# Sums of squares of the norms in four 32-partition groups, joined by two products

## The chip, the cores and the metric

The program runs on the 8 cores of one Trainium2 chip, each with its own data and the same instructions; no core waits for another. Engines of a core: PE (TensorE, matrix products, results in eight PSUM banks `pd0` to `pd7` of 128 x 512 floats), DVE (VectorE), ACT (ScalarE), POOL (GpSimd) and SP (SyncE, which here issues DMAs). Each engine works through its own instructions in order, and they meet by semaphores. The metric is the time of one execution on the slowest core, in microseconds (us).

## The reference

One decoder layer on a prompt of 2048 tokens and 16 short sequences of 8 tokens per core, width 1024. `_rms` stands in front of each of its three parts and at the end.

```python
def _rms(x, w):
    xf = x.astype(jnp.float32)
    out = xf * lax.rsqrt(jnp.mean(xf * xf, axis=-1, keepdims=True) + EPS) * w.astype(jnp.float32)
    return out.astype(x.dtype)

x = x + 0.5 * _swiglu(_rms(x, g_ffn1), w_ffn1_in, w_ffn1_out)
mix, new_state = _mixer(_rms(x, g_mix), ...)
x = x + mix
x = x + 0.5 * _swiglu(_rms(x, g_ffn2), w_ffn2_in, w_ffn2_out)
# after the layer: y = _rms(x, g_final)
```

`_mixer` projects, runs a state-space recurrence and a gated linear attention over chunks of tokens, and projects back.

## The kernel before

A core holds its 2176 tokens as `xT`, features on partitions: eight blocks (kc) of 128 features by tokens. Tokens are cut into two halves h: half 0 has two tiles of 512, half 1 three of 384 (the last one splits into two of 192 at the very end). A half goes through the first FFN, the projections and the output projection, then the second FFN; half 0's recurrence runs between half 1's first FFN and projections, half 1's between half 0's output projection and second FFN.

The order of all this is written out by hand as one list of units (`make_order`), and each engine walks the same list and does its part of each unit. So a unit's place sets its place in every queue. Units that matter here: `FA`/`FU` (gate and up product of 128 FFN columns, 8 products each; ACT does Tanh of the gate, DVE multiplies twice), `FB` (down product, 5 or 6 products, DVE adds to `xT`), `WO` (output projection, 8 products, DVE adds to `xT`), `TM`, `XB`, `QK`, `GD`, `GK` (projections), `y` (the recurrence's first products, which read `b_xdt`; unit `xd` makes that on DVE) and `WL` (POOL issues a weight load).

A norm (j, h, ti), with j = 0, 1, 2 for the three in the layer, is: `NS`, ACT squares eight blocks of `xT` into bf16; `N1`, PE multiplies them with the 128 x 128 ones matrix `onesb` and adds up in one bank, so that every partition has the sum, then ACT makes `rstd` by Ln and Exp (`rsqrt`, L1222) and for two or three blocks multiplies by the gain into a buffer; `N2`, eight multiplies into `X` (`b_xn`), most on DVE, those two or three on POOL. The norm at the end is `YS`, `Y1`, `Y2`, with the result stored by SP. There are 15 and 6 of them. `rstd` is a single 512-column buffer. `weave` mixes one list evenly into another; `ahead` puts the squares `gap` units earlier. The eight banks are dealt in turn, four of them while a recurrence runs (between the units `FOUR` and `EIGHT`). `AX`, just behind `N1` of the norm (1,0,0), is a small Exp on ACT with a multiply by -1 behind it on DVE.

On the engines' side, L934 is PE's `mm`, L1198 ACT's `act`, L1455 and L1452 DVE's `stt` and `tt`, L1717 POOL's.

Of the kernel before, what the change touches and what calls it, by code (L numbers as in the profile page):

```python
# [274 lines left out]
def proj_units(h, norms, nxt):  # L275
# [24 lines left out]
    for k in range(n + 3):  # L300
# [26 lines left out]
    return out + nxt[2:6] + late[:1] + nxt[6:10] + nxt[11:] + late[1:]  # L327
# [85 lines left out]
def make_order():  # L413
# [17 lines left out]
    fin = lambda h, ti: [("YS", h, ti), ("Y1", h, ti)] + [("Y2", h, ti, kc) for kc in range(8)]  # L431
# [6 lines left out]
    o += u[:k] + weave(u[k:n], fins) + u[n:]  # L438
# [38 lines left out]
class Plan:  # L477
# [3 lines left out]
    def __init__(self, order):  # L481
# [22 lines left out]
        def psum(i, until):  # L504
# [3 lines left out]
            turn_b += 1  # L508
            i["bank"], i["bank_free"] = b, held[b]
            held[b] = until  # L510

        def take(i, kind, ring, until):
# [15 lines left out]
            last[b] = until  # L528

# [10 lines left out]
        for u in order:  # L540
# [21 lines left out]
            elif k in ("N1", "Y1"):  # L562
                i["rstd"], rread = rread, {}
                i["sq"] = self.at[("NS" if k == "N1" else "YS",) + u[1:]]["ac"]
                psum(i, ("ac", c["ac"] + 1))
                c["pe"] += 1
                c["ac"] += 2
                i["pooled"] = {}
                kcs, bufs = pooled(*u[1:]) if k == "N1" else pooled_end(*u[1:])
                for n, kc in enumerate(kcs):  # L570
                    take(i, "gb" if k == "N1" else "ob", bufs, ("gx", c["gx"] + 1 + n))
                    c["ac"] += 1
                    i["pooled"][kc] = i["gb" if k == "N1" else "ob"][-1] + (c["ac"],)
                if k == "Y1":
                    y1pe = c["pe"]
            elif k == "N2":
                j, h, ti, kc = u[1:]
                i["rs"] = self.at[("N1", j, h, ti)]["ac"] + 2
# [1504 lines left out]
```

## Time and profile before

| | us |
|---|---|
| median of 3 runs (1430.92 to 1449.63) | 1431.29 |
| the profiled execution | 1428.85 |
| its span on core 1, the slowest | 1427.3 |
| spans of the other cores | 1418.6 to 1427.1 |
| PE busy in the span | 1357.3 |
| DVE, ACT, POOL busy | 861.6, 539.1, 383.3 |

The span goes from the first to the last instruction of a core. Busy time is the time in which an engine had at least one instruction running; for PE, products overlap in their pipelines, so that a busy PE can still be slower than it might be.

### The profile page before, as it was taken

The numbers are of one execution on the slowest core, as the hardware profiler recorded it, in microseconds if no ns is written. First come the engines' busy times: TensorE is split into PE (matmuls) and PEld (weight loads), VectorE is DVE, ScalarE is ACT, GpSimd is POOL, SyncE is SP. The second block draws the span as 40 slices with busy tenths as digits, with TensorE's granted clock in tenths as the row PEclk, the third lists the DMA queues.
The fourth block names the chain that finished last, engine by engine and source line by source line (L and its number), as shares of the span: only waits on it lengthen the run. The fifth ranks groups of instructions, "written<-read, shape, count | busy, mean of one in ns | idle before, by whom it ended". The sixth has DMA issues, their size and how long they took to land.

```text
span 1427.3 us, 25319 instructions; the slowest of 8 cores (1418.6 to 1427.3 us)
## 1 busy us (share of the span) xinstructions
PE 1357.3 (95%) x7789; PEld 721.6 (51%) x7789; DVE 861.6 (60%) x1613; ACT 539.1 (38%) x1263; POOL 383.3 (27%) x512
## 2 busy tenths in 40 slices
PE   4999999899989999999889998999999999999996
PEld 1344444344456566665445444444454565665664
DVE  1444454456678766776855656767677554454656
ACT  2301001567643234335667654243333432203025
POOL 0010010110334454443610434545444220000002
PEclk9999999899999999999999999999999999999998
DMA  8863543375688866563456863766663433634523
GB/s 192 214 101 61 82 65 64 66 155 135 171 196 229 205 121 123 127 131 90 93 150 154 189 144 59 172 127 123 149 136 65 78 69 55 115 65 88 113 58 133
DMA packets 107953, 173.60 MB, mean 122 GB/s; under 512 B 26392, under 2 KB 63280, under 8 KB 107824
## 3 DMA queue, kind: packets, MB, share of 16 engines
q0 software_dynamic: 26784, 86.16, 37.0%
q1 hardware_dynamic: 81040, 85.84, 19.6%
q8 instruction: 67, 1.10, 0.3%
q14 instruction: 62, 0.51, 0.1%
HBM read 219.95 MB, written 38.16 MB: 181 GB/s over the span
## 4 chain that ended last, share of the span: by engine, by line
PE 79%; DVE 7%; issue 4%; ACT 4%; DMA 4%; POOL 1%; SPq 1%; DVEq 0%; ACTq 0%; POOLq 0%
PE pd L934 78%; DMA b_x<-xT 2%; DVE b_xn L1455 2%; ACT b_buf L1198 1%; DVE b_buf L1455 1%; DMA b_ST<-st_ssd 1%; ACT L1198 1%; DVE b_x L1455 1%; DMA zg_t<-b_buf 1%; DVE b_gT L1452 0%; DVE b_xdt L1452 0%; ACT b_rstd L1198 0%; PE pd L1145 0%; SPq L1984 0%; DVE b_gT L1455 0%
## 5 line engine op out<-in xcount | busy, mean ns | idle before, releaser
L934 PE MATMUL pd<-b_xn,b_ring 128*128 128x384 bf16 (+2 forms) x4040 | 779.3, 351 | 22.8 <-DVE b_xn L1455 15.7
L934 PEld LDWEIGHTS pd<-b_xn,b_ring 128*128 128x128 bf16 (+1 forms) x4040 | 393.5, 98 | 378.9 <-issue 49.9
L934 PE MATMUL pd<-b_gT,b_ring 128*128 128x384 bf16 (+2 forms) x1800 | 336.9, 346 | 1.4 <-DVE b_x L1455 0.7
L1198 ACT ACTIVATE b_buf<-pd 128x384 f32<-128x384 f32 (+1 forms) x268 | 143.3, 538 | 492.1 <-PE pd L934 457.6
L1455 DVE SCALAR_TENSOR_TENSOR b_buf<-b_buf,pd 128x384 f32<-128x384 f32 (+1 forms) x220 | 133.5, 607 | 286.1 <-ACT b_buf L1198 285.9
L1727 POOL DMA_DIRECT2D b_ring<-wst x186 | 104.3, 561 | 678.9 <-PE pd L934 637.4
L934 PEld LDWEIGHTS pd<-b_gT,b_ring 128*128 128x128 bf16 x1800 | 174.4, 99 | 148.9 <-issue 6.1
L1455 DVE SCALAR_TENSOR_TENSOR b_x<-pd,b_x 128x384 f32<-128x384 f32 (+2 forms) x328 | 190.6, 596 | 73.5 <-PE pd L934 72.3
L1452 DVE TENSOR_TENSOR b_gT<-b_buf,pd 128x384 bf16<-128x384 f32 (+1 forms) x220 | 133.4, 606 | 38.0 <-PE pd L934 29.7
L1455 DVE SCALAR_TENSOR_TENSOR b_xn<-b_x,b_pv,b_rstd 128x384 bf16<-128x384 f32 (+1 forms) x92 | 82.8, 930 | 27.4 <-ACT b_rstd L1198 26.0
L934 PE MATMUL pd<-b_ring,b_xn 128*128 128x512 bf16 x408 | 96.7, 386 | 0.5 <-DVE b_x L1455 0.5
L1198 ACT ACTIVATE b_xn<-b_x 128x512 bf16<-128x512 f32 (+1 forms) x96 | 51.1, 570 | 52.9 <-DVE b_x L1452 21.7
L934 PEld LDWEIGHTS pd<-b_ring,b_xn 128*128 128x128 bf16 x408 | 39.6, 99 | 50.9 <-issue 8.7
L934 PE MATMUL pd<-b_mixed,b_ring 128*128 128x384 bf16 (+1 forms) x320 | 59.6, 347 | 0.0
L1455 DVE SCALAR_TENSOR_TENSOR b_buf<-b_gT,b_pv,b_buf 128x384 f32<-128x384 f32 (+2 forms) x72 | 42.4, 615 | 25.9 <-ACT b_buf L1198 22.3
L1455 DVE SCALAR_TENSOR_TENSOR b_gT<-b_gT,b_pv 128x384 f32<-128x384 f32 (+2 forms) x72 | 43.2, 625 | 21.6 <-ACT b_gT L1198 20.9
L1198 ACT ACT_TABLE_LOAD x25 | 32.1, 1283 | 49.5 <-PE pd L934 39.3
L1717 POOL TENSOR_TENSOR b_xn<-b_buf,b_rstd 128x384 bf16<-128x384 f32 (+1 forms) x28 | 34.2, 1237 | 58.4 <-ACT b_buf L1198 58.3
L934 PEld LDWEIGHTS pd<-b_mixed,b_ring 128*128 128x128 bf16 x320 | 31.3, 98 | 27.4
L1389 ACT CAST b_STb<-b_ST 128x512 bf16<-128x512 f32 x16 | 9.9, 618 | 89.4 <-DVE b_ST L1452 89.4
L934 PE MATMUL pd<-b_xn,b_onesb 128*128 128x512 bf16 (+1 forms) x96 | 23.8, 373 | 18.7 <-ACT b_xn L1198 17.0
L1198 ACT ACTIVATE b_dec<-b_bca,b_nac 128x128 bf16<-128x128 f32 x136 | 41.5, 391 | 0.0
(159 smaller groups left out, 1075.6 us busy)
## 6 DMA issues: line engine op xcount, KB each, us to landing
b_ring<-wst POOLq DMA_DIRECT2D x120, 512.0 KB, 6.8
b_ring<-wst POOLq DMA_DIRECT2D x32, 384.0 KB, 6.1
b_ring<-wst POOLq DMA_DIRECT2D x32, 320.0 KB, 5.0
b_bca<-acum_t SPq DMA_DIRECT2D x17, 512.0 KB, 8.3
zg_t<-b_buf SPq DMA_DIRECT2D x28, 256.0 KB, 4.1
b_qkb<-qkb_t SPq DMA_DIRECT2D x17, 384.0 KB, 6.1
b_x<-xT SPq DMA_DIRECT2D x3, 1536.0 KB, 17.4
b_xc<-xc_t SPq DMA_DIRECT2D x17, 256.0 KB, 4.7
```

Of the source, the lines that this page charges most:

```text
L934: return e.matmul(out, lhsT=lhsT, rhs=rhs, start=start, stop=stop)
L1198: return e.activation(out=out, in_=in_, func=func, **kw)
L1389: e.copy(out=STb, in_=ST).then_inc(sem["STb"], 1)
L1452: return e.tensor_tensor(out=out, in0=a, in1=b, op=op)
L1455: return e.scalar_tensor_tensor(out=out, in0=a, scalar=s, in1=b, op0=op0, op1=op1)
L1717: return e.tensor_tensor(out=out, in0=a, in1=b, op=op)
L1727: e.dma_start(out=slotv(s)[:, 0:cols], in_=wst_d[src, :, 0:cols]).then_inc(sem["w%d" % P.place[s]], 16)
```

## The change

In 16 of the 21 norms (all but the five in `IN_ONE`) the eight products of the sums are 32 columns wide, `onesb[:, 0:32]`: block kc goes to the 32 partitions from 32 * (kc % 4), so that the bank holds four partial sums, each on 32 partitions. ACT then copies the bank to bf16 (`hilo[:, 0]`), DVE writes the remainder, the bank minus that copy, also as bf16 (`hilo[:, 1]`; unit `NL` or `YL`), and two products of full width with `onesb` add the two over all 128 partitions (unit `NC` or `YC`). That gives 32 times the sum, which Ln's scale divides out. `hilo` lies in the memory of `rstd`.

```diff
+def joined(k, *where):
+    return [] if (k + "1",) + where in IN_ONE else [(k + "L",) + where, (k + "C",) + where]
 def norm(j, h, ti):
-    return [("NS", j, h, ti), ("N1", j, h, ti)] + [("N2", j, h, ti, kc) for kc in range(8)]
+    return [("NS", j, h, ti), ("N1", j, h, ti)] + joined("N", j, h, ti) + [("N2", j, h, ti, kc) for kc in range(8)]
 def ahead(units, nrm, gap):
-    return nrm[:1] + units[:gap - 1] + weave(units[gap - 1:], nrm[1:])
+    k = gap - 1
+    if nrm[2][0] not in ("NL", "YL"):
+        return nrm[:1] + units[:k] + weave(units[k:], nrm[1:])
+    return nrm[:1] + units[:k] + nrm[1:2] + split_sums(units[k:], nrm[2:])
+def split_sums(units, nrm):
+    return units[:1] + nrm[:1] + units[1:2] + nrm[1:2] + weave(units[2:], nrm[2:])
...
# tensor
-                        x = mm(b[:, 0:n], onesb, src(kc), kc == 0, kc == 7)
+                        if one:
+                            x = mm(b[:, 0:n], onesb, src(kc), kc == 0, kc == 7)
+                        else:
+                            r = 32 * (kc % 4)
+                            x = mm(b[r:r + 32, 0:n], onesb[:, 0:32], src(kc), kc < 4, kc >= 4)
...
+                    at.wait_ge("dv", i["lo"])
+                    mm(b[:, 0:n], onesb, hilo[:, 0, 0:n], True, False)
+                    mm(b[:, 0:n], onesb, hilo[:, 1, 0:n], False, True).then_inc(sem["pe"], 1)
...
# scalar
+                def part_sums(i, h, ti):
+                    n = xtile(h, ti)[1]
+                    free_rstd(i)
+                    at.wait_ge("pe", i["pe"] + 1)
+                    e.copy(out=hilo[:, 0, 0:n], in_=Dk[i["bank"]][:, 0:n]).then_inc(sem["ac"], 1)
...
-                    act(rstd[:, 0:n], Dk[i["bank"]][:, 0:n], AF.Ln, bias=epst, scale=1.0 / D).then_inc(sem["ac"], 1)
+                    act(rstd[:, 0:n], Dk[i["bank"]][:, 0:n], AF.Ln, bias=epst, scale=1.0 / (D * equal)).then_inc(sem["ac"], 1)
...
# vector
+                def low(i, h, ti):
+                    n = xtile(h, ti)[1]
+                    at.wait_ge("pe", i["sums"])
+                    at.wait_ge("ac", i["hi"])
+                    tt(hilo[:, 1, 0:n], Dk[i["bank"]][:, 0:n], hilo[:, 0, 0:n], ALU.subtract).then_inc(sem["dv"], 1)
```

The rest of the diff does the bookkeeping: `N1` takes a bank that stays held until `NL`, `NC` takes a second one until Ln; `free_rstd` (the wait for the last reader of `rstd`) stands before the copy instead of before Ln; and where a norm is placed by hand in `proj_units` and `make_order`, the two new units are put between the others. With a gap of 2, a norm was `NS`, two units, `N1`, one unit, `N2`...; it is now `NS`, one unit, `N1`, one unit, `NL`, one unit, `NC`, one unit, `N2`... on the same units.

The largest regrouping is at the norm (2,0,1), in the first units of half 0's second FFN. PE there, before (`b_ring` are weights, so x32 are four units; `b_identb` and `b_xc` belong to the recurrence, `b_xdt` is its unit `y`):

```order
L934 MATMUL pd<-b_xn,b_ring 128x512 x32
L1082 MATMUL pd<-b_identb,b_xc 128x128 x6
L934 MATMUL pd<-b_xc 128x128 x2
L934 MATMUL pd<-b_xn,b_onesb 128x512 x8
L934 MATMUL pd<-b_xn,b_ring 128x512 x32
L934 MATMUL pd<-b_xdt,b_dec 128x64 x8
```

and now:

```order
L986 MATMUL pd<-b_xn,b_ring 128x512 x24
L986 MATMUL pd<-b_xn,b_onesb 32x512 x8
L986 MATMUL pd<-b_xn,b_ring 128x512 x8
L1153 MATMUL pd<-b_identb,b_xc 128x128 x6
L986 MATMUL pd<-b_xc 128x128 x2
L986 MATMUL pd<-b_xn,b_ring 128x512 x8
L986 MATMUL pd<-b_rstd,b_onesb 128x512 x2
L986 MATMUL pd<-b_xn,b_ring 128x512 x24
L986 MATMUL pd<-b_xdt,b_dec 128x64 x8
```

The sums moved a unit (x8) ahead, and the join (`b_rstd,b_onesb`) follows two units and the recurrence's small products later; three units stand between it and `y`. ACT at the same place, before (`b_buf<-pd` is a Tanh, `b_xs` the recurrence, the two `b_rstd` Ln and Exp, `b_buf<-b_x,b_pv` the gains):

```order
L1198 ACTIVATE b_dec<-b_bca,b_nac 128x128 x8
L1383 COPY b_xs<-pd 128x512
L1384 COPY b_Bt<-pd 128x256
L1198 ACTIVATE b_rstd<-pd,b_epst 128x512
L1198 ACTIVATE b_rstd<-b_rstd 128x512
L1198 ACTIVATE b_buf<-b_x,b_pv 128x512 x3
L1198 ACTIVATE b_buf<-pd 128x512 x2
```

and now, with `CAST b_rstd<-pd` the new copy:

```order
L1269 ACTIVATE b_dec<-b_bca,b_nac 128x128 x8
L1302 CAST b_rstd<-pd 128x512
L1477 COPY b_xs<-pd 128x512
L1478 COPY b_Bt<-pd 128x256
L1269 ACTIVATE b_buf<-pd 128x512
L1269 ACTIVATE b_rstd<-pd,b_epst 128x512
L1269 ACTIVATE b_rstd<-b_rstd 128x512
L1269 ACTIVATE b_buf<-b_x,b_pv 128x512 x3
L1269 ACTIVATE b_buf<-pd 128x512
```

One Tanh of the two now stands ahead of Ln, Exp and gains. DVE at the same place, before (`b_buf<-b_buf,pd` and `b_gT` are the two multiplies of an FFN unit, `b_xn` those of the norm):

```order
L1452 TENSOR_TENSOR b_gT<-b_buf,pd 128x512
L1452 TENSOR_TENSOR b_dec<-b_dec,pd 128x512 x2
L1455 SCALAR_TENSOR_TENSOR b_buf<-b_buf,pd 128x512
L1455 SCALAR_TENSOR_TENSOR b_xn<-b_x,b_pv,b_rstd 128x512 x2
L1452 TENSOR_TENSOR b_gT<-b_buf,pd 128x512
L1452 TENSOR_TENSOR b_xdt<-b_xs,b_dtT 128x512
L1452 TENSOR_TENSOR b_xdtw<-b_xdt,b_E 128x512
```

and now:

```order
L1546 TENSOR_TENSOR b_gT<-b_buf,pd 128x512
L1546 TENSOR_TENSOR b_dec<-b_dec,pd 128x512 x2
L1546 TENSOR_TENSOR b_rstd<-pd,b_rstd 128x512
L1549 SCALAR_TENSOR_TENSOR b_buf<-b_buf,pd 128x512
L1546 TENSOR_TENSOR b_gT<-b_buf,pd 128x512
L1546 TENSOR_TENSOR b_xdt<-b_xs,b_dtT 128x512
L1546 TENSOR_TENSOR b_xdtw<-b_xdt,b_E 128x512
L1549 SCALAR_TENSOR_TENSOR b_xn<-b_x,b_pv,b_rstd 128x512 x2
```

The multiplies of the norm stood ahead of `b_xdt` and now stand behind it; the subtraction `b_rstd<-pd,b_rstd` is new.

## Rows read from the trace of the kernel before

**Rows 1.** The page, part 1: busy us (share of the span) xinstructions
```profile
PE 1357.3 (95%) x7789; PEld 721.6 (51%) x7789; DVE 861.6 (60%) x1613; ACT 539.1 (38%) x1263; POOL 383.3 (27%) x512
```

**Rows 2.** The page, its fourth part: engines in the chain that ended last
```profile
PE 79%; DVE 7%; issue 4%; ACT 4%; DMA 4%; POOL 1%; SPq 1%; DVEq 0%; ACTq 0%; POOLq 0%
```

**Rows 3.** Waits of PE: us in total, times, longest
```profile
PE pd L934 <- DVE b_xn L1455: 15.7, 22, 2.6
PE pd L934 <- DVE b_xdt L1452: 7.2, 4, 4.0
```

**Rows 4.** Timeline of PE, then PEld: start us, duration, operation xcount
```profile
526.54 0.22 PE L934 MATMUL pd<-b_SGb,b_qz 128*128 128x128 bf16 x1
526.69 0.30 PE L934 MATMUL pd<-b_vt,b_ktT 128*64 128x128 bf16 x4
526.93 1.47 PE L934 MATMUL pd<-b_xn,b_ring 128*128 128x384 bf16 x8
...
526.69 0.14 PEld L934 LDWEIGHTS pd<-b_vt,b_ktT 128*64 128x64 bf16 x4
```

**Rows 5.** Timeline around the norms (1,1,0) and (1,1,1)
```profile
668.64 0.38 PE L934 MATMUL pd<-b_qz,b_kt 128*128 128x128 bf16 x4
...
668.87 3.43 PE L934 MATMUL pd<-b_gT,b_ring 128*128 128x384 bf16 x20
...
670.02 3.41 ACT L1198 ACTIVATE b_xn<-b_x 128x384 bf16<-128x384 f32 x8
...
672.91 1.48 PE L934 MATMUL pd<-b_xn,b_onesb 128*128 128x384 bf16 x8
...
674.23 2.60 PE L934 MATMUL pd<-b_gT,b_ring 128*128 128x384 bf16 x15
...
676.56 0.58 ACT L1198 ACTIVATE b_rstd<-pd,b_epst 128x384 f32<-128x384 f32 x1
...
686.17 0.58 ACT L1198 ACTIVATE b_rstd<-pd,b_epst 128x384 f32<-128x384 f32 x1 [1.82 <-POOL b_xn L1717]
```

**Rows 6.** Timeline around the norm (2,0,1)
```profile
850.73 1.89 PE L934 MATMUL pd<-b_xn,b_onesb 128*128 128x512 bf16 x8
...
852.81 1.28 ACT L1198 ACT_TABLE_LOAD   x1 [0.28 <-PE pd L934]
...
857.37 1.28 ACT L1198 ACT_TABLE_LOAD   x1
...
859.36 0.69 DVE L1455 SCALAR_TENSOR_TENSOR b_buf<-b_buf,pd 128x512 f32<-128x512 f32 x1 [6.40 <-ACT b_buf L1198]
...
863.54 0.59 PE L934 MATMUL pd<-b_xdt,b_dec 128*128 128x64 bf16 x8 [4.02 <-DVE b_xdt L1452]
```

**Rows 7.** Timeline around the norm (1,0,0)
```profile
264.98 0.17 DVE L1461 TENSOR_SCALAR b_pv<-b_pv 128x8 f32<-128x8 f32 x1 [5.62 <-ACT b_pv L1198]
...
265.70 2.95 DVE L1455 SCALAR_TENSOR_TENSOR b_xn<-b_x,b_pv,b_rstd 128x512 bf16<-128x512 f32 x1
```

**Rows 8.** Timeline, the sums of the norm (0,1,0)
```profile
310.30 3.21 PE L934 MATMUL pd<-b_mixed,b_onesb 128*128 128x384 bf16 x8
```

**Rows 9.** Timeline around the norm (0,1,2)
```profile
397.59 1.28 ACT L1198 ACT_TABLE_LOAD   x1 [3.98 <-DVE b_xn L1455]
...
401.99 0.56 DVE L1455 SCALAR_TENSOR_TENSOR b_buf<-b_buf,pd 128x384 f32<-128x384 f32 x1 [4.48 <-ACT b_buf L1198]
```

**Rows 10.** Timeline after the norm (2,0,0)
```profile
839.90 0.38 PE L934 MATMUL pd<-b_xn,b_ring 128*128 128x512 bf16 x1 [1.04 <-DVE b_xn L1455]
```

**Rows 11.** Timeline around the end norms (1,0) and (1,1)
```profile
1396.17 1.28 ACT L1198 ACT_TABLE_LOAD   x1 [1.73 <-PE pd L934]
...
1398.78 0.62 DVE L1455 SCALAR_TENSOR_TENSOR b_buf<-b_x,b_pv,b_rstd 128x384 f32<-128x384 f32 x1 [1.21 <-ACT b_rstd L1198]
...
1405.64 0.32 PE L934 MATMUL pd<-b_mixed,b_onesb 128*128 128x384 bf16 x1 [1.14 <-ACT b_mixed L1198]
```

More of the change, by code:

```diff
@@ L314, in proj_units @@
             out += nxt[1:2] + [("DE", h)]
+            if nxt:
+                out += other[done:done + 1] + nxt[2:3]
+                done += 1
+        if k == 3:
+            out += nxt[3:4]
         if k in (2, 3, 4) and 4 * (k - 2) < len(CHUNKS[h]):
@@ L326, in proj_units @@
         return out
-    return out + nxt[2:6] + late[:1] + nxt[6:10] + nxt[11:] + late[1:]
+    return out + nxt[4:8] + late[:1] + nxt[8:12] + nxt[13:14] + late[1:2] + nxt[14:15] + late[2:]
 def sample_slots():
@@ L437, in make_order @@
     n = len(u) - 60
-    o += u[:k] + weave(u[k:n], fins) + u[n:]
+    mid = weave(u[k:n], [x for x in fins if x[0] not in ("YL", "YC")])
+    for ti in range(nA):
+        j = mid.index(("Y1", 0, ti))
+        mid[j + 1:j + 3] = mid[j + 1:j + 2] + [("YL", 0, ti)] + mid[j + 2:j + 3] + [("YC", 0, ti)]
+    o += u[:k] + mid + u[n:]
     o += fin(1, 4)
@@ L528, in take, with gains, root @@
             last[b] = until
+        def gains(i, u):
+            y = u[0][0] == "Y"
+            c["ac"] += 2
+            i["pooled"] = {}
+            kcs, bufs = pooled_end(*u[1:]) if y else pooled(*u[1:])
+            for n, kc in enumerate(kcs):
+                take(i, "ob" if y else "gb", bufs, ("gx", c["gx"] + 1 + n))
+                c["ac"] += 1
+                i["pooled"][kc] = i["ob" if y else "gb"][-1] + (c["ac"],)
+        def root(k, *where):
+            return self.at[(joined(k, *where) or [(k + "1",) + where])[-1]]
         def cols_of(h, ti):
@@ L564, in __init__ @@
                 i["sq"] = self.at[("NS" if k == "N1" else "YS",) + u[1:]]["ac"]
+                psum(i, ("ac", c["ac"] + 1) if u in IN_ONE else "open")
+                c["pe"] += 1
+                if k == "Y1":
+                    y1pe = c["pe"]
+                if u in IN_ONE:
+                    gains(i, u)
+                else:
+                    c["ac"] += 1
+            elif k in ("NL", "YL"):
+                s = self.at[(k[0] + "1",) + u[1:]]
+                i["hi"], i["sums"], i["bank"] = s["ac"] + 1, s["pe"] + 1, s["bank"]
+                held[s["bank"]] = ("dv", c["dv"] + 1)
+                c["dv"] += 1
+            elif k in ("NC", "YC"):
+                i["lo"] = self.at[(k[0] + "L",) + u[1:]]["dv"] + 1
                 psum(i, ("ac", c["ac"] + 1))
                 c["pe"] += 1
[L567 to L575, printed above, removed]
+                gains(i, u)
             elif k == "N2":
                 j, h, ti, kc = u[1:]
[L578 removed]
+                s = root("N", j, h, ti)
+                i["rs"] = s["ac"] + 2
                 i["sq"] = self.at[("N1", j, h, ti)]["pe"] + 1
                 i["xfree"] = max(xread[b] for b in cols_of(h, ti))
[L581 removed]
+                i["pool"] = s["pooled"].get(kc)
                 by = "gx" if i["pool"] else "dv"
@@ L949, in weights, with sums @@
                     return slotv(s)
-                def sums(i, src, n):
+                def sums(i, src, n, one):
                     b = bank(i)
```

67 lines of the change are left out of this document (48 added, 19 removed).

## Prediction

> **What bounds the kernel now.** I read the page first. PE is busy 95% of the span and DVE 60% [rows 1], and PE is 79% of the chain that ended last [rows 2]: a microsecond less PE work is at best a microsecond less time, and only where PE is not waiting. So the next view is what PE waited for: besides the start, 15.7 us for normalised tiles (`b_xn`) and 7.2 us for `b_xdt`, both from DVE [rows 3]. Then I read the timeline at each of the 21 places where PE sums squares, since 16 of them change. Three kinds appear: places where PE runs through, places where PE is held by the norm's chain (squares, sums, Ln, Exp, multiplies), and places where an engine is held at the head of its queue by norm work.
>
> **PE work per norm.** Eight 384-column sums run from 672.91 to 674.23 [rows 5]: 0.165 each, 1.32 in all. Eight 512-column ones take 1.89 us with the last one's 0.38 in it [rows 6, 10]: (1.89 - 0.38) / 7 = 0.216 each, 1.73 in all. No 32-column group exists in the trace; the nearest are the four products of `b_vt,b_ktT`, 64 columns wide, into alternate halves. They start at 526.69 and the last ends 0.30 us later [rows 4], while four full-width ones of the same length take 0.38 us and hand over after 0.23 [rows 5], 0.056 each. So two halves do run together. But the group starts 0.09 us later than 526.54 + 0.056, and the next product starts 0.24 after it, about 0.10 more than two rounds (0.056 each) with 0.02 of exposed weight load. Entering costs 0.09, leaving 0.10. I assume four quarters behave as two halves do: eight sums are two rounds. 384 columns: 0.09 + 0.165 + 0.02 + 0.165 + 0.10, plus the join of two full products 0.33, is 0.87, a saving of 0.45. 512 columns: 0.09 + 0.216 + 0.02 + 0.216 + 0.10 + 0.43 = 1.07, saving 0.66. Ten and six of them: 4.5 + 4.0 = 8.5 us, if PE never waits. If the groups did not overlap, each norm would cost 0.33 or 0.43 for the join plus 0.19 more than now.
>
> The Trainium skill, "TensorE: Matmul & The Clock Gate", Part 3 (The mechanism), says that a weight load passes a running product only when it goes to other rows of the array, which column groups do not. By that rule each second round would wait for the first to end and then for its loads, about 0.1 us instead of 0.02, some 1.3 us over 16 norms. The row speaks against it: four loads take 0.14 us together, beside the products [rows 4]; I keep 0.02. "TensorEngine Tiling (Array Packing)", Key Properties, says that changing the tiling drains the engine; the trace agrees, and the 0.09 and 0.10 are its price.
>
> **What is added elsewhere.** Per norm ACT copies the sums to bf16 (priced as the Ln of the same shape, 0.58 [rows 5]), DVE subtracts (as a 384-column operation with a PSUM operand, 0.56 [rows 9]), and only then the join, Ln and Exp. Sums start one unit earlier (5 products 0.8 us, 8 products 1.3 or 1.7), the join two units after them. The copy writes into `rstd`, so it now waits for the last reader of the norm before, where earlier only Ln did. Behind the waiting join stand all later products; behind the waiting subtraction all PSUM evacuations.
>
> **Term by term** (tile named by norm, half, tile):
> - PE runs through at (1,0,1), (1,1,2), (2,1,0 to 2) and the end norms (0,0), (0,1): 0.66 + 0.45 + 1.35 + 1.32 = 3.8, less 0.5 at (2,1,0) and (2,1,1), where one WO unit (1.3 us) no longer covers the last squares: -3.3.
> - (2,0,1): ACT does table load, Ln, Exp, three gain copies and a second table load from 852.81 before the Tanh of the next unit; DVE sits 6.40 us until 859.36 behind that Tanh, and PE then waits 4.02 us for `b_xdt`, late for the same reason [rows 6]. After, the Tanh of (m=2) stands ahead of Ln on ACT, and `b_xdt` ahead of the multiplies on DVE; it is ready before PE asks. The next Tanh is late instead, about 859.5, and PE has four banks: by their rotation it needs that bank only after about 863, so PE does not stop: -4.0, and -0.66 for the sums: -4.7. If the stop only moves to the next Tanh, -0.7 at most.
> - (1,0,0): DVE sat 5.62 us until 264.98 because the unit AX waits for an Exp behind all the norm's ACT work, and then lost 2.95 us in one multiply beside POOL [rows 7]. After, that Exp stands directly behind the copy, with the table load, near 260.4. DVE starts 4.5 us earlier, but the subtraction queues behind it to 262 and PE, there at 260.3, waits 1.7. The last multiply should end 1 to 2 us earlier: -1.5 (0 to -3).
> - (0,1,0): the sums already follow ACT's squares, 3.21 us for eight [rows 8]; no gain, join added: +0.4. (0,1,1): PE stands at DVE's multiplies either way: 0.
> - (0,1,2): Ln waits for the `rstd` readers until 397.6 and DVE 4.48 us for a Tanh behind two table loads [rows 9]. The Tanh is freed, but copy, subtraction and join follow 397.6 in series and the next Tanh is held: +1.0.
> - (1,1,0) and (1,1,1): four banks, squares from 670.02 to 673.43 [rows 5]; sums placed a unit earlier (671.3) stand until 673.5, so PE is over 1 us later and Ln, at 676.56 before, near 678. At (1,1,1) Ln stood 1.82 us for POOL's last reader until 686.17 [rows 5]; now the copy waits there, and with subtraction and join Ln is 1.7 us later, PE standing about 1. Part is caught by DVE evacuating meanwhile: +2.5 for the two.
> - (2,0,0): Ln 1.1 us later, PE already stands for these tiles (1.04 us in one of four stops [rows 10]): +0.8.
> - End norm (1,0): table load at 1396.17 becomes about 1397.5 (join waits 0.6 for DVE). The chain from `rstd` at 1398.78 over eight multiplies, evacuations and squares reaches PE, which stands 1.14 at its last step at 1405.64 [rows 11]. It moves by 1.3, less one evacuation done ahead: +1.0.
>
> Sum: -3.3 - 4.7 - 1.5 + 0.4 + 0 + 1.0 + 2.5 + 0.8 + 1.0 = -3.8 us, against the profiled span of 1427.3: 1423.5. That execution took 1428.85 in all, 1.6 outside the span, and stands 2.4 below the median of the runs shown, 1431.29. The same difference on the median: 1427.5.
>
> **Rivals.**
> - *The new hand-offs cost more than the sums give (slower).* The join needs ACT, then DVE, within two units; with 5-product units that is 1.6 us against 0.33 for the last product to end, 0.58, 0.56 and DVE's queue. If DVE's backlog makes PE stand 1 us longer than I took at each of the eight joins among FB and WO units, the time is 1435.5; from 0.5 us each (3.8 / 8) the change is no gain. For it: at (1,1,1) copy, subtraction and join all hang on POOL's last reader [rows 5]. Against: DVE is idle 40% of the span [rows 1].
> - *Four groups do not overlap.* 0.52 and 0.62 more per norm instead of 0.45 and 0.66 less: 17 us on PE, of which about 13 where PE sets the time: 1440. Against: the halves of [rows 4].
> - *The losses don't come.* If DVE and ACT have room and both held queues are freed, -8.5 - 4: about 1419.
> - *The held Tanh only moves:* PE stops 4 us at the next one after (2,0,1), and (1,0,0) gains nothing: +4.0 + 1.5, 1433 at most, 1431 if half of it comes.
>
> **Chances and range.** Forecast (1423 to 1430.5) 0.55; held Tanh moves 0.12; losses don't come 0.13; hand-offs cost more 0.14; no overlap 0.06. The range leaves out no overlap and the tips of its neighbours, 0.1 to 0.15 in all: 1419.5 to 1437. A measurement of this kernel tells about 2%, 29 us, from no change, and no case reaches it: faster 0.01, within 0.98, slower 0.01.
>
> **What would show it.** In the changed profile: first-of-eight to next product near 0.45 (384) and 0.55 us (512) for the sums; no 4 us stop for `b_xdt` after (2,0,1); AX done near 260; PE standing about a microsecond at the joins of (1,0,0) and (1,1,1) and little elsewhere; Ln about 1.3 later in the tail. Sums at 0.165 a product would make the overlap wrong; a new 4 us stop at the following Tanh, or joins standing 1 us everywhere, would make the forecast wrong.

## The result and the profile after

The changed kernel takes 1442.07 us (median of 17 runs; lowest 1437.41), the kernel before 1431.56 on the same chips (lowest 1429.31). The ratio is 1.0057 (95% interval 1.0046 to 1.0068): 8 us slower, where 3.8 us faster was forecast, and within 2% as said. Against the 1431.29 of the forecast that is 1439.4, outside the range of 1419.5 to 1437. Disturbed executions are left out of all ratios.

The profiled execution took 1440.03 us, its span is 1438.5 on core 4, the other cores have 1429.6 to 1437.5. The page (busy time, then the chain that ended last) and PE's waits answer to [rows 1 to 3]:

```profile
PE 1354.3 (94%) x7750; PEld 716.1 (50%) x7821; DVE 867.7 (60%) x1629; ACT 547.4 (38%) x1281; POOL 381.3 (27%) x512
...
PE 81%; DVE 7%; issue 4%; DMA 3%; ACT 3%; SPq 1%; POOL 0%; DVEq 0%; ACTq 0%; POOLq 0%
```

```profile
PE pd L986 <- ACT b_xn L1269: 19.9, 9, 7.4
PE pd L986 <- DVE b_xn L1549: 17.1, 16, 3.4
PE pd L986 <- DVE b_rstd L1546: 5.5, 8, 1.2
...
PE pd L986 <- DVE b_buf L1549: 3.4, 2, 3.2
```

PE has 3 us less busy time (1354.3 against 1357.3) in a span that is 11 us longer, so it stands 14 us more: 5.5 us of it for the remainder in front of eight joins, 3.4 for the bank that DVE has not evacuated, and more for squares (ACT `b_xn`).

Where the time went shows best from PE's weight loads: apart from those of `onesb` the two traces have the same 7621, in the same order. For each I take the median of its start over the eight cores, in both, and subtract. The differences between a few of them, beside the forecast's terms (us; minus is faster):

| stretch of the kernel before | holds | forecast | changed kernel |
|---|---|---|---|
| start to 252 | first FFN | 0 | -0.8 |
| 252 to 313 | (1,0,0), (1,0,1), AX | -2.2 | -2.9 |
| 313 to 364 | projections, (0,1,0) | +0.4 | +0.2 |
| 364 to 379 | first FA of half 1, (0,1,1) | 0 | +3.5 |
| 379 to 416 | (0,1,1), (0,1,2) | +1.0 | +6.6 |
| 416 to 660 | recurrence, no norm | 0 | +1.2 |
| 660 to 738 | (1,1,0) to (1,1,2) | +2.0 | +7.4 |
| 813 to 875 | (2,0,0), (2,0,1) | -3.9 | -3.6 |
| 875 to 1139 | end of second recurrence, (2,1,0), (2,1,1) | -0.4 | -1.7 |
| 1139 to 1387 | (2,1,2), end norms (0,0), (0,1) | -1.8 | -0.1 |
| 1387 to 1409 | tail, end norm (1,0) | +1.0 | +0.9 |

The 416 to 660 row is one place, 476 to 483, where every kernel below has between 0.3 and 4.8 us more than this one trace of before. I count it as spread: PE stands there for ACT's `b_mixed` on some cores and not on others, and the place takes between 6.3 and 13.7 us from core to core, 6.3 on the quickest core of nearly every kernel. The profiled execution of before lies 2.4 us below its median of three. The totals of the traces come out 1 to 7 us worse than the timed ratios (2.7 for the changed kernel, 6.9 for the version called `best` below, whose places add up to 0.0 where the ratio has -6.9); only `later_join` comes out 4 us better. So the ratio is the verdict on a whole, and the trace on a place.

**The sums.** Timeline of PE on core 3 at the norm (2,1,2), and the joins of the end norms (0,0) and (0,1); the first lines answer to [rows 5]:

```profile
1149.73 0.51 PE L986 MATMUL pd<-b_xn,b_onesb 128*32 128x384 bf16 x8
1150.17 2.77 PE L986 MATMUL pd<-b_xn,b_ring 128*128 128x384 bf16 x16
1152.92 0.49 PE L986 MATMUL pd<-b_rstd,b_onesb 128*128 128x384 bf16 x2
1153.24 40.46 PE L986 MATMUL pd<-b_xn,b_ring 128*128 128x384 bf16 x248
...
1202.59 0.59 PE L986 MATMUL pd<-b_rstd,b_onesb 128*128 128x512 bf16 x2 [0.43 <-DVE b_rstd L1546]
...
1311.18 0.59 PE L986 MATMUL pd<-b_rstd,b_onesb 128*128 128x512 bf16 x2 [0.75 <-DVE b_rstd L1546]
```

From the first sum to the next product are 0.44 us, the forecast said 0.45; the join is 0.32. At 512 columns (core 3's end norm (0,0), 1199.48 to 1200.03) it is 0.55, as forecast. The four groups run side by side: the second round starts 0.16 us (384 columns) and 0.22 us (512) behind the first, one product's time, so its loads are not exposed. But at the end norms PE stands 0.43 and 0.75 for the remainder.

**(2,0,1) and (1,0,0)**, core 1, answering to [rows 6, 7]:

```profile
859.14 0.59 PE L986 MATMUL pd<-b_rstd,b_onesb 128*128 128x512 bf16 x2 [0.56 <-DVE b_rstd L1546]
...
862.17 0.68 DVE L1546 TENSOR_TENSOR b_xdt<-b_xs,b_dtT 128x512 bf16<-128x512 bf16 x1
...
863.57 3.44 DVE L1549 SCALAR_TENSOR_TENSOR b_xn<-b_x,b_pv,b_rstd 128x512 bf16<-128x512 f32 x2
...
864.75 0.40 PE L986 MATMUL pd<-b_xdt,b_dec 128*128 128x64 bf16 x8
...
871.92 0.59 PE L986 MATMUL pd<-b_qz,b_kt 128*128 128x128 bf16 x4 [2.77 <-DVE b_t L1546]
```

```profile
258.14 0.17 DVE L1555 TENSOR_SCALAR b_pv<-b_pv 128x8 f32<-128x8 f32 x1 [0.93 <-ACT b_pv L1269]
...
259.98 0.59 PE L986 MATMUL pd<-b_rstd,b_onesb 128*128 128x512 bf16 x2 [0.46 <-DVE b_rstd L1546]
```

The 4.02 us stop for `b_xdt` is gone, but PE stands 2.77 us for `b_t` seven microseconds later: `b_t` is made on DVE too, now behind the norm's multiplies, which moved behind `b_xdt`. Both stops are followed by a lower clock (core 1: granted 0.64 in 864 to 868 before, 0.63 in 872 to 876 after), worth some 1.6 us each by the starts of PE's loads. AX waits 0.93 instead of 5.62.

**First FA of half 1 and (0,1,2).** PE on core 3, its clock there (columns: time, PE busy and count, granted clock, DMA share, GB/s), then core 1, answering to [rows 9]:

```profile
364.43 0.51 PE L986 MATMUL pd<-b_mixed,b_onesb 128*32 128x384 bf16 x8
368.38 0.32 PE L986 MATMUL pd<-b_xn,b_ring 128*128 128x384 bf16 x1 [3.43 <-DVE b_xn L1549]
```

```profile
370.00:374.00 4.00, 3.80 (x11) 0.50 1.00 200
374.00:378.00 4.00, 4.00 (x15) 0.67 1.00 259
```

```profile
395.24 0.48 ACT L1302 CAST b_rstd<-pd 128x384 bf16<-128x384 f32 x1 [4.67 <-DVE b_xn L1549]
...
397.43 0.48 PE L986 MATMUL pd<-b_rstd,b_onesb 128*128 128x384 bf16 x2 [0.56 <-DVE b_rstd L1546]
...
402.40 0.56 DVE L1549 SCALAR_TENSOR_TENSOR b_buf<-b_buf,pd 128x384 f32<-128x384 f32 x1 [4.66 <-ACT b_buf L1269]
...
405.45 4.42 DVE L1549 SCALAR_TENSOR_TENSOR b_xn<-b_x,b_pv,b_rstd 128x384 bf16<-128x384 f32 x4
...
410.48 1.85 PE L986 MATMUL pd<-b_xn,b_ring 128*128 128x384 bf16 x6 [3.34 <-DVE b_buf L1549]
```

PE comes 3 us earlier to the multiplies of (0,1,0) and stands 3.43 us instead of 0.50; then its clock is at 0.50, the lower of its two levels, 1.2 GHz. At (0,1,2) DVE still stands 4.66 us for a Tanh behind two table loads; then four multiplies in a row stand ahead of the evacuations, and PE stands 3.34 us for one of its four banks.

**(1,1,0) and (1,1,1)**, core 1, answering to [rows 5]:

```profile
671.87 2.48 PE L986 MATMUL pd<-b_xn,b_onesb 128*32 128x384 bf16 x8
...
674.44 0.48 ACT L1302 CAST b_rstd<-pd 128x384 bf16<-128x384 f32 x1 [0.56 <-PE pd L986]
...
676.79 0.55 DVE L1546 TENSOR_TENSOR b_rstd<-pd,b_rstd 128x384 bf16<-128x384 f32 x1
...
677.49 0.48 PE L986 MATMUL pd<-b_rstd,b_onesb 128*128 128x384 bf16 x2 [0.62 <-DVE b_rstd L1546]
...
687.85 0.48 ACT L1302 CAST b_rstd<-pd 128x384 bf16<-128x384 f32 x1 [1.18 <-POOL b_xn L1824]
...
689.32 0.55 DVE L1546 TENSOR_TENSOR b_rstd<-pd,b_rstd 128x384 bf16<-128x384 f32 x1
...
690.97 0.58 ACT L1269 ACTIVATE b_rstd<-pd,b_epst 128x384 f32<-128x384 f32 x1 [2.64 <-PE pd L986]
```

The sums, a unit earlier, follow ACT's squares (2.48 us). At (1,1,0) the copy is done at 674.92, but DVE comes to the subtraction at 676.79, behind the recurrence's work in its queue. Ln of (1,1,1) comes 3.1 us behind the start of the copy that takes its old place: copy, DVE's queue, subtraction, PE's queue, join.

### The profile page after: what moved, and what is told of

It is laid out like the page before. It is cut to its first block, busy times and chain, and to the rows that moved or that the text cites. A ratio compares the mean times of both kernels' runs of the same rounds, so it can differ in the third digit from the quotient of the medians.

```text
span 1438.5 us, 25341 instructions; the slowest of 8 cores (1429.6 to 1438.5 us)
## 1 busy us (share of the span) xinstructions
PE 1354.3 (94%) x7750; PEld 716.1 (50%) x7821; DVE 867.7 (60%) x1629; ACT 547.4 (38%) x1281; POOL 381.3 (27%) x512
## 4 chain that ended last, share of the span: by engine, by line
PE 81%; DVE 7%; issue 4%; DMA 3%; ACT 3%; SPq 1%; POOL 0%; DVEq 0%; ACTq 0%; POOLq 0%
PE pd L986 80%; DMA b_x<-xT 2%; DVE b_xn L1549 2%; DMA b_ST<-st_ssd 1%; DVE b_buf L1549 1%; DVE b_x L1549 1%; ACT L1269 1%; ACT b_buf L1269 1%; DVE b_gT L1549 1%; PE pd L1216 0%; DVE b_gT L1546 0%; ACT b_rstd L1269 0%; SPq L2091 0%; PE pd L1153 0%; DVE b_xdt L1546 0%
## 5 line engine op out<-in xcount | busy, mean ns | idle before, releaser
L986 PE MATMUL pd<-b_xn,b_ring 128*128 128x384 bf16 (+3 forms) x4003 | 779.5, 351 | 28.0 <-DVE b_xn L1549 17.1
L1549 DVE SCALAR_TENSOR_TENSOR b_xn<-b_x,b_pv,b_rstd 128x384 bf16<-128x384 f32 (+1 forms) x92 | 79.8, 901 | 24.0 <-ACT b_rstd L1269 24.0
L986 PE MATMUL pd<-b_xn,b_onesb 128*32 128x384 bf16 (+2 forms) x96 | 18.5, 378 | 21.3 <-ACT b_xn L1269 19.9
```

What stands on the lines that cost most here:

```text
L986: return e.matmul(out, lhsT=lhsT, rhs=rhs, start=start, stop=stop)
L1549: return e.scalar_tensor_tensor(out=out, in0=a, scalar=s, in1=b, op0=op0, op1=op1)
```

## The experiments

Except where said, the order of each is put together by one helper: the units of a norm stand either where the kernel before has them or where the changed one has them, all others stand alike in both. `WHOLE` lists norms with full-width sums and without copy, subtraction and join. The diffs are against the changed kernel with this helper.

### The column groups alone, and the order alone

```diff
+AS_BEFORE = ALL       # every norm's units at the places of before, nothing joined
-    sums(i, src, n, ("N1", j, h, ti) in WHOLE)
+    sums(i, src, n, ("N1", j, h, ti) in IN_ONE)
```


> The order of the kernel before, and of the change only the column groups: the sums of the 16 norms go to four 32-column groups, and Ln reads the partial sums as they stand (no copy, no subtraction, no join, so each row of rstd holds the sum of two chunks out of eight: this part of the computation is left out). Measured in the two traces: eight sums of 384 take 0.44 us instead of 1.32, of 512 0.55 instead of 1.73, so PE has 10 x 0.88 + 6 x 1.18 = 15.9 us less work. Theory A (the groups do save PE time, and what the change loses comes from its hand-offs and its order): where PE runs through, about half of the 16 places, the saving reaches the end, minus 6 to minus 11 us, ratio 0.992 to 0.996. Theory B (PE only arrives earlier at its next wait, stands longer there and gets the lower clock for it, so that saved sums never pay): ratio 0.999 to 1.001.

Measured (`groups_only`): 0.994 (0.9923 to 0.9957), 8.6 us faster. Theory A. Of the 15.9 us of PE work that is gone, little more than half reaches the end.

```diff
+AS_BEFORE = []
+WHOLE = ALL
```


> The order of the changed kernel with the sums of the kernel before: all units stand where the change puts them (sums one unit earlier, AX and two XB/QK units moved, multiplies in fewer units), but the sums are eight full-width products into one bank and Ln follows them directly; copy, subtraction and join are gone. Nothing of the result is left out. Theory A (sums placed a unit earlier make PE stand for ACT's squares): the three norms (1,1,0) to (1,1,2), which cost about 7.4 us between them in the changed kernel, still cost 5 us or more, the 4 us stop for b_xdt after (2,0,1) stays away, and the whole is at 1.000 to 1.004. Theory B (the chain copy, subtraction, join is what costs, there and at (0,1,2)): both places are within 2 us of the kernel before, and the whole is at 0.995 to 0.998, since the gains at (1,0,0) and (2,0,1) are left alone.

Measured (`order_only`): 1.0015 (1.0005 to 1.0024), 2 us slower. Neither theory in full: the total is A's, but (1,1,x) costs 1.0 us, not 5, and (0,1,x) 3.7 instead of 10.1. Nor does the stop for `b_xdt` stay away, as theory A had it: Ln follows the sums directly here, so it stands ahead of the Tanh on ACT again, and PE stands 2.62 us (line below). So this is the changed kernel's order without its late Ln. The placement is the smaller part of the loss; the sums at (1,1,0) do follow ACT's squares here too (core 1, below), which costs 2.4 us up to 667, but 1.4 of them are caught up by 738:

```profile
673.35 2.57 PE L1168 MATMUL pd<-b_xn,b_onesb 128*128 128x384 bf16 x8
...
865.67 0.39 PE L1168 MATMUL pd<-b_xdt,b_dec 128*128 128x64 bf16 x8 [2.62 <-DVE b_xdt L1728]
```

So the groups are worth 8.6 us without a join, and the order without the late Ln costs 2. If the parts add up, the join with all that hangs on it takes some 15 us: 8.1 + 8.6 - 2.1 = 14.6.

The same kernel has the multiplies of (0,1,2) four to a unit as well (DVE, core 1):

```profile
400.93 4.42 DVE L1731 SCALAR_TENSOR_TENSOR b_xn<-b_x,b_pv,b_rstd 128x384 bf16<-128x384 f32 x4
```

But PE never stands for `b_buf`, the bank, between 379 and 416 there, on cores 1 and 3. So the four multiplies alone don't make the 3.34 us stop.

### (0,1,x) and (1,1,x) as before

```diff
+AS_BEFORE = WHOLE = [N(0,1,0), N(0,1,1), N(0,1,2)]
```


> The changed kernel, but the three norms (0,1,0), (0,1,1), (0,1,2) as before: full-width sums, their units at the places they had, no copy, subtraction and join. Between these places all eight cores lost 9.5 to 11 us in the changed kernel. Theory A (the loss belongs to these three norms' own hand-offs and to the multiplies four to a unit): the whole falls by 8 to 11 us against the changed kernel, ratio to the kernel before 0.998 to 1.000, and the granted clock of 0.50 in the 370 to 376 us stretch of core 1 is gone. Theory B (the recurrence behind them sets the time and is late for another reason, so that most of it only moves): 1.003 to 1.006.

```diff
+AS_BEFORE = WHOLE = [N(1,1,0), N(1,1,1), N(1,1,2)]
```


> The changed kernel, but the three norms (1,1,0), (1,1,1), (1,1,2) as before in sums and places. In the changed kernel eight sums there take 2.4, 3.7 and 2.3 us with PE standing for squares, and the stretch costs about 7.4 us. Theory A (this cost is these norms' own): 6 to 8 us less than the changed kernel, ratio to the kernel before 1.000 to 1.0015. Theory B (the recurrence's own chain catches up with any gain there, or the loss is from the lower mean clock): at most 3 us less, ratio 1.0035 or more.

Measured (`no_01`, `no_11`): 1.004 (1.0026 to 1.0055) and 1.0055 (1.004 to 1.007), both in theory B's range. But the places say A: 364 to 416 costs 2.2 us instead of 10.1 in the first, 660 to 719 is 0.3 us faster instead of 6.6 slower in the second. In both, 719 to 738 costs 3.9 and 4.4 us, where the changed kernel loses 0.8, and nothing that these edits touch stands there. The longest of PE's waits there, core 1 of the second:

```profile
PE pd L1168 <- ACT b_mixed L1703: 3.6, 1, 3.6
```

That place is where the recurrence gives its four banks back. PE takes PSUM banks in rotation, each join takes one more, and the banks come back at different times, the one of `mix` last. Counted in the order, the rotation stands there at bank 1 in the kernel before and, by chance, in the changed one (16 splits, eight of them ahead of it), and at bank 6, that of `mix`, in these two (five ahead).

```diff
+AS_BEFORE = WHOLE = [N(1,1,0), N(1,1,1), N(1,1,2)]
                 banks = [0, 1, 2, 3]
+                turn_b = {0: 2, 1: 1}[u[1]]
...
                 banks = list(range(8))
+                turn_b = {7: 1, 16: 7}[p]
```


> The kernel with norms (1,1,0) to (1,1,2) as before, and in addition the PSUM rotation set, at the four places where the recurrence takes or returns banks, to the bank at which it stood in the kernel before (every split norm takes one bank more, so behind 3 or 8 of them the rotation stands elsewhere). Without that, this kernel lost 3.8 us at one place, 729 us, where neither norm nor order differs from before, PE standing 3.6 us (core 1) for ACT's b_mixed, and 1.4 us behind the end of the second recurrence. Theory A (the next product got the bank that the recurrence's last mix still held, because the rotation stood at 6 instead of 1): both are gone, 4 to 6 us less than with norms (1,1,x) as before alone, ratio to the kernel before 1.0010 to 1.0030. Theory B (the mix is late for its own reasons, PE would stand for it in any bank): both stay, 1.0045 or more.

Measured (`no_11_turn`): 1.0034 (1.0021 to 1.0047). 719 to 738 falls from +4.4 to +0.3 and 1065 to 1139 from -0.1 to -1.5: theory A at both. The wait for `b_mixed` is gone from the same window:

```profile
PE pd L1170 <- DVE b_gT L1739: 1.7, 1, 1.7
```

The total missed A's range because the third number, the rotation where the first recurrence takes its banks, made 379 to 416 dearer, 10.4 instead of 6.0. That was then tried alone:

```diff
                 banks = [0, 1, 2, 3]
+                turn_b = 2        # was 3 and 2; EIGHT is kept at 1 and 1
```


> The changed kernel with one number changed: where the first recurrence takes four of the eight banks, the rotation over the other four stands at 2, as in the kernel before, instead of 3 (and it is set back to the changed kernel's own 1, 2 and 1 at the three later places). Theory A (which of the four banks is next decides how long PE stands behind (0,1,2), where DVE is late with its evacuations; the kernel without the norms (1,1,x) split lost 3.2 us around 408 us, and 8.1 with this number at 2): 3 to 6 us more than the changed kernel, ratio to the kernel before 1.008 to 1.010. Theory B (the 5 us there belonged to that profile's cores, as the rotation over four equal banks makes no difference): 1.0045 to 1.0065.

Measured (`after_rot`): 1.009 (1.0074 to 1.0106), theory A: 379 to 416 costs 10.4 us instead of 6.6; behind it no place is dearer by more than the spread. PE stands once, core 1, where it stood 1.12 and 3.34:

```profile
413.85 8.40 PE L1170 MATMUL pd<-b_xn,b_ring 128*128 128x384 bf16 x38 [8.66 <-DVE b_buf L1733]
```

```diff
+AS_BEFORE = WHOLE = [N(0,1,0), N(0,1,1), N(0,1,2)], and the rotation of before
```


> The changed kernel with norms (0,1,0) to (0,1,2) as before, and the PSUM rotation set at the four places of the recurrences to the bank of the kernel before. Theory A (the losses are three separate ones: (1,1,x), about 7.4 us less what the rotation does, is left; the 4.1 us at 729 us and 1.4 behind 1104 us go with the rotation): 4 to 6 us less than with (0,1,x) as before alone, ratio to the kernel before 0.999 to 1.002. Theory B (the loss at 729 us follows from the late norms (1,1,x) before it, whatever the bank): 1.003 or more.

Measured (`no_01_turn`): 1.0021 (1.0011 to 1.0031), at the edge of A's range; 719 to 738 is 0.4 instead of 3.9, behind 1065 -1.5 instead of -0.1. Left is (1,1,x): 6.6 us from 660 to 738.

### What in the hand-off costs

```diff
-    at.wait_ge("dv", i["lo"])
-    mm(b[:, 0:n], onesb, hilo[:, 0, 0:n], True, False)
-    mm(b[:, 0:n], onesb, hilo[:, 1, 0:n], False, True)
+    at.wait_ge("ac", i["hi"])
+    mm(b[:, 0:n], onesb, HI(n), True, True)
```


> The changed kernel without the remainder: DVE's subtraction and the join's second product are left out, so the mean square has only the bf16 precision of the partial sums; copy, join and order stay. The join waits for ACT's copy alone. Theory A (the hand-off through DVE's queue is what costs at (0,1,2) and (1,1,1), where PE stands for DVE and DVE for ACT): of the 9.4 and 5.8 us lost there at least half goes, 7 us or more less than the changed kernel, ratio to the kernel before 1.001 or less. Theory B (it is the copy's wait for the last reader of rstd, or the order of the units): only the products' own time goes, 16 second products of 0.165 or 0.216 us, 1 to 3 us in all, ratio 1.0035 to 1.005.

```diff
-        rstd = sb("rstd", 512)
+        rstd = sb("rstd", 576)
+        own = rstd[:, 384:576].bitcast(BF16)     # the copy of seven norms goes here
```


> As the kernel without the remainder, and for the seven 384-column norms (0,1,1), (0,1,2), (1,1,0) to (1,1,2), (2,1,1), (2,1,2) the copy writes behind rstd instead of into it, so that it need not wait for the last multiplies of the norm before; Ln waits for them, as in the kernel before. Theory A (the copy's wait for the last reader of rstd puts copy and join behind that reader, which costs at (0,1,2) and (1,1,1)): 3 to 6 us less than the kernel without the remainder. Theory B (that wait only replaces the one Ln had anyway, 0.58 + 0.3 us of copy and join behind it): at most 1.5 us less.

The first of the two edits also lets the bank of the partial sums go after ACT's copy, where the changed kernel holds it until DVE's subtraction.

Measured (`no_remainder`, `own_hi`): 0.9982 (0.9971 to 0.9994), 10.7 us less than the changed kernel, and 0.9985 (0.9975 to 0.9995), no less. So theory A in the first, and B in the second: with the remainder gone, the copy's wait for the last reader of `rstd` costs nothing beyond what Ln had. By place, no remainder saves 4.6 of 7.4 us at 660 to 738, 2.3 of 10.1 at 364 to 416, and 2.2 at 1139 to 1387, where PE stood for DVE at two of three joins. It also loses 3.2 at 313 to 364 (`own_hi` 1.3), and that is the clock: behind the sums of (0,1,0), eight products that take 3.2 us, the granted clock falls for some microseconds, on five of its eight cores here, on none in the changed kernel and on two, 1 and 5, in the kernel before. Core 1, first here, then in the changed kernel:

```profile
312.00:316.00 4.00, 4.00 (x12) 0.50 0.99 249
```

```profile
312.00:316.00 4.00, 4.00 (x23) 1.00 1.00 283
```

Of the (0,1,x) loss, +7.8 stays. The order without the late Ln has 3.7; the other 4.1 came with the copy and one product alone. The stop for a bank is still there (core 1):

```profile
412.81 3.57 PE L1171 MATMUL pd<-b_xn,b_ring 128*128 128x384 bf16 x12 [3.42 <-DVE b_buf L1733]
```

So it needs the join: its later Ln, or the bank that it takes among four. Which of these was not tried apart.

```diff
-    return units[:1] + nrm[:1] + units[1:2] + nrm[1:2] + weave(units[2:], nrm[2:])
+    return units[:1] + nrm[:1] + units[1:3] + nrm[1:2] + weave(units[3:], nrm[2:])
```


> The changed kernel with every join that its general rule places (all but those of (0,1,x) and of the end norms (0,0), (0,1)) one unit later, three units behind the sums' subtraction slot instead of two; multiplies follow it. Theory A (PE stands at the joins because copy and subtraction have not come through the queues of ACT and DVE within two units): the 5.8 us lost around (1,1,1) fall by 3 or more and nothing else grows, the whole 3 to 5 us faster than the changed kernel. Theory B (the join is not where the time goes; Ln and the multiplies come later and PE stands as long or longer for b_xn behind them): 0 to 4 us slower than the changed kernel.

Measured (`later_join`): 1.0101 (1.0064 to 1.0137), against 1.0057 (1.0046 to 1.0068): no gain, as theory B says, but 6 us slower where B had at most 4. The two intervals just overlap, and the places add up to 10.9 us against the changed kernel's 10.7, so that the two can't be told apart. By place it trades: 379 to 416 falls by 3.1 and 660 to 738 by 2.4 (5.0 instead of 7.4; inside it 690 to 710 grows by 1.9), while 813 to 853 grows by 2.3 and 859 to 875 by 3.1. The expectation leaves out that the rule also places the join of (0,1,2); it moved too, and the stops for `b_rstd` (0.56) and `b_gT` (1.12) there are gone. So theory A holds at (0,1,2) and (1,1,x), and what it wins there is lost at (2,0,0) and (2,0,1). A later join at the first two places alone was not tried.

### The clock

```diff
                 def FA(i, f, h, g, m, ti):
+                    if (f, h, g, m, ti) == (0, 1, 0, 0, 0):
+                        b = bank(i)
+                        for _ in range(56):
+                            mm(b[:, 0:128], onesb, onesb)
```


> The changed kernel, with 56 products of 128 columns (0.055 us each, 3.1 us) put ahead of the first FA unit of tile (0,1,0), into the bank that this unit then starts anew; nothing of the result is touched. There PE stands 3.4 us for b_xn at 365 us, 0.5 in the kernel before, and has granted clock 0.50 in the 4 us from 370 and 0.64 in the next 4: 13 products take 5.2 us. Theory A (the half clock follows from PE's standing, and is worth 2.5 us here): the clock stays at 1.00 or nearly, the stretch of 18.6 us becomes 16.2, and the whole is 1.5 to 3 us faster than the changed kernel. Theory B (PE waits for DVE product by product, so that its clock hardly matters there, or it falls all the same): within 1 us of the changed kernel.

Measured (`clock_fill`): 1.0065 (1.0045 to 1.0085), no gain that shows. Core 3, PE in the two stretches shown above:

```profile
370.00:374.00 4.00, 2.46 (x9) 1.00 1.13 247
374.00:378.00 4.00, 4.00 (x22) 1.00 1.02 177
```

The clock stays at 1.00 and 364 to 379 costs 1.4 us instead of 3.5. So the half clock did follow from PE's standing and was worth 2.1 us there: A for the mechanism. But 379 to 416 costs 7.6 instead of 6.6, PE being earlier at DVE's next backlog, so that 1.0 of the 2.1 us is lost again, and the total is B's, with an interval that just reaches A's.

### What is worth keeping

```diff
+AS_BEFORE = WHOLE = [N(0,1,x), N(1,1,x)], and the rotation of before
```


> Norms (0,1,0) to (0,1,2) and (1,1,0) to (1,1,2) as before, the other ten split as in the changed kernel, and the PSUM rotation as before where the recurrence takes and returns banks. Theory A (the places are independent once the rotation is the same): what is left of the changed kernel's differences is -2.9 at (1,0,0) and (1,0,1), about -3 at (2,0,1), -1.5 at the end of the second recurrence, -0.3 at (2,1,x) and +0.9 in the tail, so minus 5 to minus 8 us against the kernel before, ratio 0.9945 to 0.9965. Theory B (time gained ahead of a recurrence is lost in it, as its chain is bound by other engines and by transfers): 0.998 to 1.001.

Measured (`best`): 0.9952 (0.9937 to 0.9966), theory A: 6.9 us faster than the kernel before by the ratio; its trace, as said, doesn't show this total.

```diff
+WHOLE = ALL; only N(1,0,0), N(1,0,1), N(2,0,1) and AX stand as in the change
+        out.remove(("N1", 2, 0, 1))
+        out[out.index(("NC", 2, 0, 1))] = ("N1", 2, 0, 1)
```


> The sums of the kernel before everywhere (full width, one bank, no copy, subtraction or join) and its order, with three places moved to where the change has them: the sums of (1,0,0) and (1,0,1) with AX behind the first, and for (2,0,1) the sums and with them Ln stand where the changed kernel has its join, two units later, so that ACT does the Tanh of the next FA unit ahead of Ln. Nothing is left out. Theory A (what the changed kernel gains, it gains by where Tanh, AX and xdt stand, and not by the column groups): minus 2.9 at (1,0,x) and minus 4.2 plus 3.0 around (2,0,1), minus 1.3 at the end of the second recurrence: minus 4 to minus 6.5 us in all, ratio 0.9955 to 0.997. Theory B (the groups are needed for the gain, since full sums two units later make Ln and PE late by 1.7 us): at most minus 3 us, 0.998 or more.

Measured (`moves_only`): 0.996 (0.9945 to 0.9974), theory A. No column group is left, and 5.7 of the 6.9 us are there; the intervals of the two overlap. By place the groups do win something, 813 to 853 being 2.7 us faster in `best` and 0.6 slower here, but 379 to 416 is 2.1 slower in `best` and 0.6 faster here, and the tail 1.0 slower against 0.1. PE at `b_xdt`, core 1, stands as little as in the changed kernel, and again 2.78 us for `b_t` later:

```profile
854.98 0.40 PE L1171 MATMUL pd<-b_xdt,b_dec 128*128 128x64 bf16 x8
...
862.15 0.38 PE L1171 MATMUL pd<-b_qz,b_kt 128*128 128x128 bf16 x4 [2.78 <-DVE b_t L1731]
```

```diff
+WHOLE = all but N(1,0,0), N(1,0,1), N(2,0,0), N(2,0,1); AX moved; rotation of before
```


> Only (1,0,0), (1,0,1), (2,0,0) and (2,0,1) split, AX moved; (2,1,x) and the end norms as before too, the PSUM rotation as before. Theory A (a split costs the tail 1 us at the end norm (1,0), and gives nothing at (2,1,x) and the end norms (0,0), (0,1), where the join takes back what the sums give): 0.5 to 2 us faster than the version with ten splits (0.9952), ratio 0.9938 to 0.9950. Theory B (those splits do pay, 0.45 or 0.66 each, 2.7 us for five of them, more than the tail loses): 1 us or more slower than with ten splits, 0.996 or more.

Measured (`four_split`): 0.9962 (0.9949 to 0.9975). It can't be told from the two above, so the total decides for neither theory. The tail's +1.0 is +0.1, and 1139 to 1387 is 0.0 beside -0.1: the splits at (2,1,2) and the end norms (0,0), (0,1) bring nothing, as in the changed kernel.

## Why the prediction was wrong

The places of the changed kernel add up to +10.7 us where the terms add up to -3.8, 14.5 us apart. The terms that failed most are (0,1,1) at 0 and (0,1,2) at +1.0, which measured 10.1 together, and those of the norms (1,1,x), 2.0 and 7.4. There the prediction priced copy, subtraction and join by their own durations, in series, and put at nothing what they set off: PE arriving early, standing and then running at the lower clock; a join that comes late and takes a bank of its own among four; and a subtraction that waits for its turn on DVE. Third comes the term "PE runs through", 1.7 us.

- **PE work per norm: right.** 0.44 and 0.55 us against 0.45 and 0.55, with 0.32 and 0.43 for the join. The Trainium skill, "TensorE: Matmul & The Clock Gate", Part 3 (The mechanism), says that a weight load overlaps running products only when it goes to another row group; by that the second round would have started late. It did not (0.16 and 0.22 us behind the first), so the measurement decides against it here, as the prediction's row did.
- **"PE runs through", -3.3: wrong.** At (2,1,2) and the end norms (0,0), (0,1) the measured gain is 0.1 of 1.8 us. The groups alone gain 2.9 there and the version without remainder 2.3: PE saves what was said and gives most of it back at the join, whose waits for DVE (0.43 and 0.75 there, 1.2 of the missing 1.7 us; 5.5 us in eight stops over the whole kernel) stood in no term of these norms. Where the other 0.5 us went is open. The step that failed is counting a saving on PE as time where the join had just made PE wait for DVE.
- **(2,0,1), -4.7: mechanism right, size wrong.** The `b_xdt` stop vanished (-4.2 from 853 to 859). "PE does not stop" failed: it stands 2.77 us for `b_t`, 3.0 us back. With (2,0,0), whose +0.8 did not come (813 to 853, which also holds the sums of (2,0,1), is 2.4 faster), the sum is -3.6 against -3.9: two errors that cancel, which is luck.
- **(1,0,0), -1.5, with (1,0,1), -0.66:** -2.9 measured, right in kind. The order alone has -2.8 here and the groups alone -2.5, so the two don't add up.
- **(0,1,0), +0.4:** +0.2, right: its sums still follow the squares (3.22 us on core 1). But the clock moves this place by up to 3 us from version to version.
- **(0,1,1), 0: wrong, +3.5** in 364 to 379. That "PE stands at DVE's multiplies either way" was true, but not that it costs nothing: what PE gained before is lost there (+0.8 to +1.3 in every version that leaves (0,1,x) whole, PE coming 1 to 4 us early in all of them), and a 3.43 us stop was followed by a clock of 0.50, 2.1 us by `clock_fill`. No term had the clock.
- **(0,1,2), +1.0: wrong, +6.6** in 379 to 416. Copy, subtraction and join were priced as a series behind Ln's old place; what they set off was not. The order without the late Ln, with the multiplies four to a unit, has 2.9 of it; the stop of 3.34 us for one of four banks comes with the join only, and hangs on the rotation: 8.66 us and 10.4 for the stretch with one number changed. Subtraction and second product are 1.4 of it by `no_remainder` (5.2), and a join one unit later leaves 3.5.
- **(1,1,0), (1,1,1), +2.5: mechanism right, mis-sized, +7.4** with (1,1,2). The squares are the smaller part: `order_only`, which has them, loses 1.0. Without subtraction, second product and the longer hold of the bank, 4.6 are gone (`no_remainder`); the three second products are 0.5 of that at most.
- **Tail, +1.0:** +0.9, right. PE stands 0.46 for DVE at its join (1399.13 on core 3).
- **Not forecast:** -1.5 at the end of the second recurrence (also in `order_only`, -1.3), and the rotation over the banks, which happened to stand well in the changed kernel.

Of the rivals, "no overlap" is dead. "Losses don't come" would need (0,1,x) and (1,1,x) as before, and measures 0.9952, 1424.4, still 5 us above its 1419. "The held Tanh only moves" came in part: a stop moved, to `b_t` and not to the next Tanh, 2.77 us and not 4, and (1,0,0) did gain. "Hand-offs cost more" is nearest to what happened: 1435.5 given, 1439.4 found. Its 1 us at each join was too much (5.5 us in eight stops, the longest 1.2, the six shown 0.43 to 0.75), and what the late steps set off behind two places was not in it, so that its number came near in part by luck. Its chance of 0.14 was too low: that DVE is idle 40% of the span says nothing of its queue in the stretch where PE waits.

## What to carry to other kernels

A saving on the busiest engine that needs a hand-off through two others is worth what is left after their queues at that place; try the bare saving (8.6 us here) and the bare order apart before paying for the join. Read each place for what stands behind the late step on its engine: the largest costs here were 10.1 us, much of it a stop for one of four banks and a clock that fell after another stop, and 7.4 us, most of which went with a 0.55 us subtraction that stood behind other work in DVE's queue. How late such a step may stand is a choice for each place: one unit later won 5.5 us at two places and lost 5.4 at two others. Where banks go round in rotation, one more product group shifts every later one: hold the rotation at the places that matter, or the effect of an edit and of the shift can't be told apart. And look whether the gain is the edit's: a version with the order alone has 5.7 of the 6.9 us that were worth keeping.

## What the runs showed of the hardware

- Four 32-column groups run side by side also with 384 and 512 columns to a product: eight products in 0.44 and 0.55 us instead of 1.32 and 1.73.
- A stop of PE of 3.4 us was followed by some 6 us at granted clock 0.50 to 0.67. Products without use in the stop kept it at 1.00, and saved 2.1 us in the stretch; 1.0 of that was lost in the next one, and no gain shows in the total.
- The granted clock can fall on some cores and not on others at the same place of the same execution: behind eight products drawn out to 3.2 us it was 0.50 from 312 to 316 us on five of eight cores of `no_remainder`, on no core of the changed kernel and, at about the same place, on two of the kernel before.
- The bank at which a rotation of eight stands when a long-held bank is due back decided over 3.6 us of standing (`b_mixed`), and in a rotation of four over 3.8 us (379 to 416), with the same instructions otherwise.
